# Two expert layers on one core: the dense-gates matmuls of two steps in one group

**Trace summary.** One profiled execution on the slowest core, in us unless ns is written; L12 is line 12 of the kernel. 1 busy time (PEld: TensorE's weight loads), 2 busy tenths in 40 slices (PEclk: granted clock), 3 DMA queues, 4 the chain that ended last, 5 costly groups with the idle time before them and its releaser, 6 DMA issues. The chain is left out here.

```text
span 2737.4 us, 61495 instructions
## 1 busy us (share of the span) xinstructions
PE 2490.2 (91%) x22160; PEld 2357.3 (86%) x22160; DVE 1808.4 (66%) x4125; ACT 1355.7 (50%) x2453; POOL 597.7 (22%) x490
## 2 busy tenths in 40 slices
PE   5899786878895899999999999877999999999997
PEld 3699466467895899999999999767999999999997
DVE  6612723446644397688899866584795887998665
ACT  6632534345412466555544555444666555444554
POOL 0246034126502595000000000244870000000000
PEclk9899888899987999999999999889999999999999
DMA  9722012115200355544444455322555444444552
GB/s 298 230 92 93 1 58 85 46 43 159 78 1 25 118 184 193 175 158 164 154 169 155 167 188 191 112 77 89 171 195 180 159 166 156 158 166 158 187 191 79
DMA packets 153714, 374.29 MB, mean 137 GB/s; under 512 B 8640, under 2 KB 102736, under 8 KB 136944
## 3 DMA queue, kind: packets, MB, share of 16 engines
q1 hardware_dynamic: 151072, 369.73, 40.0%
q10 hardware_dynamic: 2512, 2.82, 0.3%
HBM read 371.48 MB, written 1.05 MB: 136 GB/s over the span
## 5 line engine op out<-in xcount | busy, mean ns | idle before, releaser
L2526 ACT ACTIVATE w_hi<-ring 128x512 fp32r<-128x512 f32 x1024 | 643.2, 632 | 688.7 <-PE bank L2581 366.9
L2532 DVE TENSOR_TENSOR w_lo<-ring,w_hi 128x512 fp32r<-128x512 f32 x864 | 594.5, 691 | 311.3 <-ACT w_hi L2526 305.3
L2563 PE MATMUL bank<-x_hi,w_hi 128*128 128x256 f32 x2048 | 584.1, 285 | 1.7 <-ACT w_hi L2526 1.5
L2581 PE MATMUL bank<-hidden_hi,w_hi 128*128 128x256 f32 x2048 | 582.7, 285 | 0.6 <-ACT hidden_hi L2651 0.6
L2581 PE MATMUL bank<-hidden_lo,w_hi 128*128 128x256 f32 x2048 | 571.4, 279 | 0.0
L2563 PE MATMUL bank<-x_lo,w_hi 128*128 128x256 f32 x2048 | 571.4, 279 | 0.0
L2581 PE MATMUL bank<-hidden_hi,w_lo 128*128 128x256 f32 x2048 | 571.2, 279 | 0.0
L2563 PE MATMUL bank<-x_hi,w_lo 128*128 128x256 f32 x2048 | 571.1, 279 | 0.0
L359 POOL TENSOR_TENSOR w_lo<-ring,w_hi 128x512 fp32r<-128x512 f32 (+2 forms) x264 | 348.7, 1337 | 753.8 <-ACT w_hi L350 744.9
L2563 PEld LDWEIGHTS bank<-x_hi,w_hi 128*128 128x128 f32 x2048 | 385.4, 188 | 2.6 <-issue 1.8
L2581 PEld LDWEIGHTS bank<-hidden_hi,w_hi 128*128 128x128 f32 x2048 | 385.4, 188 | 0.8 <-ACT hidden_hi L2651 0.8
(11 more groups left out here) (511 smaller groups left out, 4411.1 us busy)
## 6 DMA issues: line engine op xcount, KB each, us to landing
ring<-in_peer_uT SPq DMA_DIRECT2D x128, 1024.0 KB, 4.9
ring<-in_peer_v SPq DMA_DIRECT2D x128, 1024.0 KB, 4.8
ring<-in_even_w_in SPq DMA_DIRECT2D x26, 1024.0 KB, 5.2
ring<-in_ada_w SPq DMA_DIRECT2D x24, 1024.0 KB, 7.2
ring<-in_odd_w_in SPq DMA_DIRECT2D x12, 1024.0 KB, 5.4
ring<-in_even_w_out SPq DMA_DIRECT2D x8, 1024.0 KB, 5.0
ring<-in_odd_w_out SPq DMA_DIRECT2D x8, 1024.0 KB, 5.4
ring<-in_peer_w_q SPq DMA_DIRECT2D x8, 1024.0 KB, 5.3
```

The source lines that it names most:

```text
L2526: act.activation(k.hi[q][:, :], k.ring[slot][:, q * PART:q * PART + PART], ACT.Copy).then_inc(k.hi_ready, 1)
L2532: eng.tensor_tensor(k.lo[q][:, :], k.ring[slot][:, q * PART:q * PART + PART], k.hi[q][:, :].bitcast(F32), ALU.subtract).then_inc(k.lo_read ...
L2563: mm = pe.matmul(k.bank[s][:, j * T:j * T + T], a[q][:, w], b[:, cc, :], start=(cc == 0 and n == 0), stop=(cc == KC - 1 and n == 2))
L2581: mm = pe.matmul(out, a[q][:, w], b[:, j, :], start=first and cc % 2 == 0 and n == 0, stop=last and cc % 2 == 1 and n == 2, skip_group_che ...
```

**Starting point.**

- median of three runs: 2733.59 us
- fastest run: 2732.76 us
- profiled execution: 2739.14 us, span 2737.4 us
- TensorE matmul, weight load: busy 2490.2 us (91%), 2357.3 us (86%)
- VectorE: busy 1808.4 us (66%)
- ScalarE: busy 1355.7 us (50%)
- gated steps of the first layer, 1140 to 1300 and 1310 to 1530 us: TensorE busy 160.0 of 160 and 218.5 of 220 us, VectorE 130.6 and 196.0 us, granted clock 1.00

**Computes.**

```python
idx = jnp.take_along_axis(cand_i, pos, axis=-1)
gate = jax.nn.softmax(best_s, axis=-1)
...
def block(args):
    xb, ib, gb = args
    h = jax.nn.gelu(jnp.einsum('md,mkd->mk', xb, exp_u[ib]).astype(F32_2), approximate=False)
    coef = (gb * h).astype(xb.dtype)
    return jnp.einsum('mk,mkd->md', coef, exp_v[ib])
```

**Change tried.** TensorE makes the dense gates of steps n and n + 1 back to back ahead of every even block, in both halves. VectorE's `gate_step` becomes `gate_pair`: it applies the gates of both steps, then fills the first one-hot buffer, makes the next low parts, and fills the second. Both buffers are filled once ahead of each half.

```diff
         with pe.Fori(0, ROUNDS) as r:
             for n in range(STEPS):
-                self.dense_gates(pe, r + ROUNDS, n)
+                if n % 2 == 0:
+                    self.dense_gates(pe, r + ROUNDS, n)
+                    self.dense_gates(pe, r + ROUNDS, n + 1)
                 self.up_column(pe, r + ROUNDS, n // PAIR, n % PAIR)
...
         with pe.Fori(1, ROUNDS) as r:
             for n in range(STEPS):
-                self.dense_gates(pe, r + 2 * ROUNDS, n)
+                if n % 2 == 0:
+                    self.dense_gates(pe, r + 2 * ROUNDS, n)
+                    self.dense_gates(pe, r + 2 * ROUNDS, n + 1)
                 self.down_column(pe, r + 2 * ROUNDS, n // PAIR, n % PAIR)
...
-    def gate_step(self, dve, phase, r, n, last=False):
-        if not last:
-            self.onehots(dve, phase, r, n + 1)
+    def gate_pair(self, dve, phase, r, n, last=False):
         self.low_block(dve, r + (phase + 1) * ROUNDS, n + 1)
         if phase == 0:
             dve.wait_ge(self.stored, ROUND + STREAM // 2)
+        else:
+            self.hidden_low(dve, r, n + 1)
         self.apply(dve, phase, r, n)
+        self.apply(dve, phase, r, n + 1)
+        if not last:
+            self.onehots(dve, phase, r, n + 2)
+        self.low_block(dve, r + (phase + 1) * ROUNDS, n + 2)
+        if phase:
+            self.hidden_low(dve, r, n + 2)
+        if not last:
+            self.onehots(dve, phase, r, n + 3)
...
                 self.onehots(dve, 0, 0, 0)
+                self.onehots(dve, 0, 0, 1)
...
         with dve.Fori(0, ROUNDS - 1) as r:
-            for n in range(STEPS):
-                self.gate_step(dve, 0, r, n)
...
+            for n in range(0, STEPS, 2):
+                self.gate_pair(dve, 0, r, n)
...
         self.onehots(dve, 1, 0, 0)
+        self.onehots(dve, 1, 0, 1)
         self.hidden_low(dve, 0, 0)
         with dve.Fori(0, ROUNDS - 1) as r:
-            for n in range(STEPS):
-                self.gate_step(dve, 1, r, n)
-                self.hidden_low(dve, r, n + 1)
...
+            for n in range(0, STEPS, 2):
+                self.gate_pair(dve, 1, r, n)
```

More of the change, by code:

```diff
@@ L2625, in tensor @@
         for n in range(STEPS):
-            self.dense_gates(pe, 2 * ROUNDS, n)
+            if n % 2 == 0:
+                self.dense_gates(pe, 2 * ROUNDS, n)
+                self.dense_gates(pe, 2 * ROUNDS, n + 1)
             self.down_column(pe, 2 * ROUNDS, n // PAIR, n % PAIR, first=n == 0)
@@ L2844, in vector @@
                 self.onehots(dve, 0, 0, 0)
+                self.onehots(dve, 0, 0, 1)
         self.low_block(dve, ROUNDS, 0)
         with dve.Fori(0, ROUNDS - 1) as r:
-            for n in range(STEPS):
-                self.gate_step(dve, 0, r, n)
-        for n in range(STEPS):
-            self.gate_step(dve, 0, ROUNDS - 1, n, n == STEPS - 1)
+            for n in range(0, STEPS, 2):
+                self.gate_pair(dve, 0, r, n)
+        for n in range(0, STEPS, 2):
+            self.gate_pair(dve, 0, ROUNDS - 1, n, n == STEPS - 2)
         self.onehots(dve, 1, 0, 0)
+        self.onehots(dve, 1, 0, 1)
         self.hidden_low(dve, 0, 0)
         with dve.Fori(0, ROUNDS - 1) as r:
-            for n in range(STEPS):
-                self.gate_step(dve, 1, r, n)
-                self.hidden_low(dve, r, n + 1)
-        for n in range(STEPS):
-            self.gate_step(dve, 1, ROUNDS - 1, n, n == STEPS - 1)
-            self.hidden_low(dve, ROUNDS - 1, n + 1)
+            for n in range(0, STEPS, 2):
+                self.gate_pair(dve, 1, r, n)
+        for n in range(0, STEPS, 2):
+            self.gate_pair(dve, 1, ROUNDS - 1, n, n == STEPS - 2)
         with dve.Fori(0, ROUNDS - 1) as r:
```

**Estimate beforehand.** The prediction took TensorE to bound the gated steps: 128 pairs, each saving one way back of 0.093 us, give 11.9 us, and 2733.6 - 11.9 = 2721.7 us. Likeliest 2722 us, range 2715 to 2732.

**Outcome.** About level: a run takes 0.21% less time than it did.

| | before | after |
|---|---|---|
| median | 2733.70 us (20 runs) | 2727.82 us (20 runs) |
| ratio to before, 95% interval | | 0.9979 (0.9972 to 0.9987) |
| profiled execution, span | 2737.4 us | 2731.0 us |
| TensorE matmul, weight load | 2490.2, 2357.3 us | 2481.7, 2352.9 us |
| VectorE | 1808.4 us | 1809.2 us |

The kernel is 5.9 us faster, a small gain clear of the noise, and half of the 11.9 us that were forecast. One of the twenty runs of the kernel before took 11967.61 us, which moves its median by 0.1 us. The two profiled executions lie 5.4 and 5.0 us above their medians (2739.14 and 2732.78 us), so what follows is read from one execution of each kernel. The page of the kernel after, its busy row and the slices, looks like the one of before; the difference has to be looked for in single steps.

The account below looks back on a forecast made before the run.

Parts of the forecast that it names:

- TensorE sets the pace where the change acts: In the 256 gated steps of the expert layers, TensorE sets the pace, at 3.25 us a step.
- A group costs 0.36 us and 0.09 us for the way back; 128 pairs bring 11.9 us: On TensorE in gated steps, pairing dense-gates groups drops one of two returns to fp32r: 128 x 0.093 us = 11.9 us.
- VectorE keeps up, with some 0.2 us to spare in the down pairs: In down pairs, VectorE's late one-hots end some 0.2 us before TensorE wants them; up steps have more room.
- One more fill may show about 1 us at the turn from up to down: At the turn from up to down, one more one-hot fill, about 1 us, may show once in a layer.

**Why the forecast had the direction right and the size twice too large.**

The main cause of the gain is TensorE's one return from bf16 to fp32r the fewer in every pair of gated steps: a pair takes 6.427 us in the mean instead of 6.506, and all stretches with gated steps together 10.9 us less. Cutting each group in two, and so doubling the returns, lengthened the step from 3.253 to 3.36 us and the kernel by 30.7 us; and TensorE's order alone, under VectorE's old order, gave the same up pairs. The main cause of the shortfall is the lead-in, the last ungated up steps ahead of the gated ones: there one more one-hot fill on VectorE lengthened a pause of TensorE from 1.0 to 2.1 us in each layer, and with the clock drop behind it 3.7 us went back in the profiled execution.

- *TensorE sets the pace where the change acts.* Right. But for the turn from up to down, its matmuls follow each other without a wait in the gated steps of both traces.
- *A group costs 0.36 us and 0.09 us for the way back; 128 pairs bring 11.9 us.* That a return costs time was right, and one fewer in a pair saves it; the size was off twice. The return measures 0.103 us in the pairs at the faster pitch (6.506 - 6.403), a little more than the 0.093 of the sum. A return of this kind starts with an fp32r weight load of 188 ns, and the bf16 loads and matmuls in front of it are short (98 ns a load; the rows stand below). The Trainium skill, "TensorE: Matmul & The Clock Gate", section "Weight-path perf modes — Fast Weight Load (FWL) and DoubleRow", says that the faster weight load is on for 128 weights that are not FP32; the two load times in the traces agree. That the load makes the cost, as the prediction had it, fits these rows; no run changed the load alone. And every second pair came out 0.05 us longer, at a pitch of 117.8 ns for 116.7, and that took about 3 us: 0.079 us a pair, 10.1 us in 128 pairs. With one bf16 matmul fewer in a pair all pairs ran at the faster pitch, with every other engine's work as it was. Yet with the same order on TensorE and one fill of VectorE moved, the pairs of one of the four gated halves did not alternate either. So what picks the slower pitch is open. The gated steps of the trace before had no such alternation to read it from; the slower pitch stood there only in some 165 matmuls ahead of the second layer's up steps (1908.7 to 1928.6 us).
- *VectorE keeps up, with some 0.2 us to spare in the down pairs.* Right: 0.26 us. The order of its work mattered as the sum had it: under the old order the late one-hots came 0.42 us after the group's start, and a down pair took 6.63 us.
- *One more fill may show about 1 us at the turn from up to down.* This step failed. The turn has a pause of 1.48 us for the last Gelu and took the fill for nothing; the first pair even won 0.45 us a layer, 0.37 more than the others, as the second group now runs while TensorE would wait for `hidden_hi` (the first two down steps took 6.95 us before, the first pair 6.50). The same extra fill was also put ahead of the first half, behind 4 us of gate splitting, where TensorE had already run dry for 1.0 us. There the sum put it at nothing, and all 1.1 us of it fell on TensorE's path: the pause grew to 2.14 us (second layer: 2.09). With the second fill two steps later it was 1.0 us again. The gain of that in time, 3.4 us between the medians, is not clear of the noise.
- *Nothing was said of the clock.* After the longer pause TensorE ran 3.4 us at 1.2 instead of 2.4 GHz in the first layer, worth 1.5 us (16 matmuls, about 0.10 us each).

The rows on the weight loads, the first from the kernel after, the second from the one before, with the mean of the fp32r ones (188 ns) and the least, median and greatest time of the bf16 ones:

```profile
L2563 PEld LDWEIGHTS bank<-x_hi,w_hi 128*128 128x128 f32 x2048 | 385.9, 188 | 4.8 <-ACT hidden L2650 4.0
L2593 PEld LDWEIGHTS bank<-small x3072: 95/98/100, 1136.5 to 2531.5; 128*128 128x128 bf16 x192
```

The sum as it was measured in one execution of each kernel: -10.9 (10.1 from the pairs, 0.8 at the two turns) + 2.2 (two longer pauses) + 1.5 (half clock) - 0.1 (rounding) = -7.3 us, and -6.4 us between the spans, -5.9 us between the medians. The 0.9 us between the first two lie outside the up and down steps and are not explained.

**What to carry to other kernels.**

On an engine that sets the pace, small groups of another data type cost a fixed return each (here 0.10 us), and joining them saves it; read it from the start times of the first two matmuls behind the group. When a change deepens a buffer by one, list every place where the extra filling is done ahead of a loop, and ask of each whether the pacing engine is already waiting there: the same 1.1 us were free at one such place and cost the full price at another, there with a clock drop in one layer of two.

**What the runs showed of the hardware.**

- The long streams of 128x256 fp32r matmuls, each with a weight load of its own, ran at one of two pitches, 116.7 and 117.8 ns, and kept it until they were interrupted: in the changed kernel for 48 matmuls at a time, elsewhere for whole stretches of some 1200 to 1580. Of the 24 stretches of this length in the six traces four ran at 117.8 ns, 1.3 to 1.8 us longer each: two with the second fill moved, one with TensorE's order alone, one with the groups cut in two. In each of these kernels the same code ran at 116.7 ns in the other layer, so a difference of 1 or 2 us between two traces can be this alone. By the formula of the Trainium skill for an isolated matmul, "TensorE: Matmul & The Clock Gate", section "Back-to-back issue gap", an estimate for 256 columns at the full clock would be 109.2 ns; the measured 116.7 ns decide here.
- A pause of TensorE of 2.1 us ahead of the gated steps was followed by 3.4 us at half clock in three of four cases (one of two layers in the changed kernel, both with one bf16 matmul fewer). A pause of 0.95 to 1.01 us at the same place was never, in eight cases (both layers of the kernel before, and of the kernels with the fill moved, with TensorE's order alone and with the groups cut in two).
